# A two-layer diffusion mixer: tile order of the output projection's second round, the next layer's norm in fused passes, and the order of the first loads

## What was changed

Four things are changed.

1. The second round takes token tile 2 of blocks 6 and 7 first, whose weights are still in the two slots from round one, then blocks 0 to 5. Blocks 6 and 7 are no longer loaded and split a second time.
2. The next layer's norm becomes: VectorE one pass (x times `amul` times reciprocal root) into `n_t`, which now has a buffer for each channel tile; ScalarE one pass (add the shift, write `h_hi`); VectorE one pass ((n_t + shift) - `h_hi`, write `h_lo`). `n_h` is gone.
3. Layer 1's first block takes token tiles 0 and 1 together, channel tile by channel tile as they come, with the norm's sum for tile 2 in the middle.
4. In the prologue the tokens are loaded ahead of the first weight blocks, VectorE adds all eight squares so that the norm's sum needs three matmuls and not six, the first row of the modulation is copied before the last two additions, and the first `h_lo` passes are moved forward.

```diff
--- before.py
+++ after.py
@@ -66,6 +66,9 @@
 LATE = ([(0, 2 * KD + j) for j in range(KD)] + [(1, j) for j in range(2 * KD)],
         [(1, 2 * KD + j) for j in range(KD)])
 SLABS = 2
+HIGHS_AT = {1: (0, 1), 2: (2, 3), 3: (4, 5), 4: (6,), 5: (7,)}
+SCALED_AT = {1: (0, 1, 2), 2: (3,), 3: (4, 5), 4: (6,), 5: (7,)}
+LOWS_AT = {2: (0, 1), 3: (2,), 4: (3, 4), 5: (5,), 6: (6, 7)}
 NORM_TILES = ((0, 1, 2), (0, 1), (2,))
 NORM_COLS = (slice(0, T), slice(0, 2 * TILE), slice(2 * TILE, T))
 
@@ -132,13 +135,21 @@
         for j in range(KD):
             order += [(("Y", br, j), True, HALF_AT[br] + j)]
     order += [(("O", j), False, 68 + j) for j in range(KD)]
-    order += [(("O2", j), False, 68 + j) for j in range(KD)]
+    order += [(("O2", j), False, 68 + j) for j in range(KD - 2)]
     return order
 
 
 def tiles_of(name):
 
     return {"O": (0, 1), "O2": (2,)}.get(name[0], tuple(range(NT)))
+
+
+def last_tile(name):
+
+    return 1 if name[0] == "O" and name[1] < KD - 2 else NT - 1
+
+
+SECOND_ROUND = [("O", KD - 2), ("O", KD - 1)] + [("O2", j) for j in range(KD - 2)]
 
 
 ORDER = weight_order()
@@ -302,8 +313,7 @@
     n_sq = at("n_sq", [P, 2, T], F32, off_s + 4 * UNIT)
     n_rs = at("n_rs", [P, T], F32, off_s + 6 * UNIT)
     n_acc = at("n_acc", [P, T], F32, off_s + 3 * UNIT)
-    n_t = at("n_t", [P, 2, T], F32, off_y + 3 * UNIT)
-    n_h = at("n_h", [P, 2, T], F32, off_y + 5 * UNIT)
+    n_t = at("n_t", [P, KD, T], F32, off_y)
     x_res = at("x_res", [P, KD, T], F32, off_h + 8 * UNIT)
 
 
@@ -378,6 +388,12 @@
         block = ctx.enter_context(nc.Block())
         SEGMENTS = ((0, T_LAT, 0), (T_LAT, T, 1))
 
+        def norm_segments(part):
+
+            cols = NORM_COLS[1 + part]
+            cut = [(max(lo_, cols.start), min(hi_, cols.stop), which) for lo_, hi_, which in SEGMENTS]
+            return [seg for seg in cut if seg[0] < seg[1]]
+
 
         units = []
         units += [(k, 0, g) for k in ("diag", "vtok") for g in range(3)]
@@ -523,13 +539,15 @@
                 for t in tiles_of(name):
                     tile(l, name, t, kt, hi, lo)
 
-            def project_as_split(l, name, his, los, first, hi=h_hi, lo=h_lo, tiles=None):
+            def project_as_split(l, name, his, los, first, hi=h_hi, lo=h_lo, tiles=None, half_way=None):
 
                 n = place[l, name]
                 tiles = tiles or tiles_of(name)
                 pe.wait_ge(w_split, n + 2)
                 banks = {t: take(l, name, t) for t in tiles}
                 for k in range(KD):
+                    if half_way and k == KD // 2:
+                        half_way()
                     pe.wait_ge(his, first + (k + 1))
                     pe.wait_ge(los, first + (k + 1))
                     for t in tiles:
@@ -588,10 +606,17 @@
                                            skip_group_check=not first)
                 mm.then_inc(s_product, 1)
 
+            def first_norm_sum():
+
+                pe.wait_ge(n_add, KD)
+                for t in range(NT):
+                    mm = pe.matmul(ps[:, t, 0:TILE], ones, n_acc[:, cols_of(t)], start=True, stop=True)
+                mm.then_inc(n_sum, 1)
+
             def norm_sum(times):
 
                 first = 3 if times else 0
-                pe.wait_ge(n_add, (times + 1) * (KD - 1))
+                pe.wait_ge(n_add, KD + times * (KD - 1))
                 for t in NORM_TILES[times]:
                     pe.matmul(ps[:, first + t, 0:TILE], ones, n_acc[:, cols_of(t)], start=True, stop=False)
                 pe.wait_ge(n_sq_s, (times + 1) * KD)
@@ -619,7 +644,7 @@
             modulation_rows(0)
             modulation_rows(1)
             modulation_turned(0)
-            norm_sum(0)
+            first_norm_sum()
             modulation_turned(1)
             modulation_rows(2)
             modulation_rows(3)
@@ -818,11 +843,7 @@
                     project_as_split(l, ("A", 0, 0), n_hi, n_lo, 0)
                     project(l, ("A", 0, 1))
                 else:
-                    pe.wait_ge(n_hi, 2 * KD)
-                    pe.wait_ge(n_lo, 2 * KD)
-                    tile(l, ("A", 0, 0), 0)
-                    norm_sum(2)
-                    tile(l, ("A", 0, 0), 1)
+                    project_as_split(l, ("A", 0, 0), n_hi, n_lo, KD, tiles=(0, 1), half_way=lambda: norm_sum(2))
                     tile(l, ("A", 0, 1), 0)
                     tile(l, ("A", 0, 1), 1)
                     project_as_split(l, ("A", 0, 0), n_hi, n_lo, 2 * KD, tiles=(2,))
@@ -872,9 +893,9 @@
                         project_as_split(l, ("O", 0), o_hi, o_lo, l * KD, m_hi, h_hi)
                     else:
                         project(l, ("O", j), KD, m_hi, h_hi)
-                for j in range(KD):
-                    project(l, ("O2", j), KD, m_hi, h_hi)
-                    if j == 0 and l + 1 < DEPTH:
+                for i, name in enumerate(SECOND_ROUND):
+                    tile(l, name, 2, KD, m_hi, h_hi)
+                    if i == 0 and l + 1 < DEPTH:
                         norm_sum(1)
 
 
@@ -928,16 +949,16 @@
                 for r in range(0, P, 32):
                     sp.dma_start(dst[r:r + 32, 0:T_LAT], src[r ^ 32:(r ^ 32) + 32, 0:T_LAT]).then_inc(b_rot[m], 16)
 
-            group_load(0)
-            group_load(1)
-            weights_load(0, 0)
-            weights_load(0, 1)
-            group_load(2)
-            group_load(3)
+            for i in range(GROUPS):
+                group_load(i)
             for k in range(KD):
                 sp.dma_start(X[:, k, :], x_in[:, k, :]).then_inc(x_in_s[k], 16)
-            for i in range(GROUPS, 2 * GROUPS):
-                group_load(i)
+            weights_load(0, 0)
+            group_load(4)
+            group_load(5)
+            weights_load(0, 1)
+            group_load(6)
+            group_load(7)
             sp.dma_start(mask_in[:, :, :], masks).then_inc(mask_in_s, 16)
             for l in range(DEPTH):
                 for i, (name, half, index) in enumerate(ORDER):
@@ -1010,7 +1031,7 @@
                         pool.wait_ge(s_product, l * len(PRODUCT_ORDER) + ends[-1])
                     elif n >= 2:
                         before = ORDER[(n - 2) % NBLK][0]
-                        pool.wait_ge(*done((n - 2) // NBLK, before, tiles_of(before)[-1]))
+                        pool.wait_ge(*done((n - 2) // NBLK, before, last_tile(before)))
                     raw = w_raw[:, slot, 0:kt * P].rearrange("p (k c) -> p k c", k=kt)
                     pool.tensor_copy(w_hi[:, slot, 0:kt, :], raw).then_inc(w_hi_done, 1)
                     pool.wait_ge(w_hi_done, n + 1)
@@ -1032,12 +1053,12 @@
                 act.drain()
                 return act.activation(out, out, ACT.Exp, scale=-0.5)
 
-            def norm_square(times, k):
-
-                if k >= 2:
-                    act.wait_ge(n_add, times * (KD - 1) + (k - 1))
+            def norm_square(times, i, k):
+
+                if i >= 2:
+                    act.wait_ge(n_add, (times and KD + (times - 1) * (KD - 1)) + (i - 1))
                 cols = NORM_COLS[times]
-                act.activation(n_sq[:, k % 2, cols], X[:, k, cols], ACT.Square).then_inc(n_sq_s, 1)
+                act.activation(n_sq[:, i % 2, cols], X[:, k, cols], ACT.Square).then_inc(n_sq_s, 1)
 
             def norm_rstd(times):
                 if times == 1:
@@ -1055,7 +1076,7 @@
             act.wait_ge(eps_set, 1)
             for k in range(KD):
                 act.wait_ge(x_in_s[k], 16)
-                norm_square(0, k)
+                norm_square(0, k, k)
             norm_rstd(0)
 
             def first_affine():
@@ -1069,26 +1090,15 @@
                                        bias=mod[:, 0, k, which:which + 1],
                                        scale=amul[:, 0, k, which:which + 1])
                     act.drain()
-                    if k == 0:
-                        act.wait_ge(ada_mm, 2)
                     act.activation(h_hi[:, k, :], X[:, k, :], ACT.Copy).then_inc(n_hi, 1)
 
-            def affine(part, k):
-
-                n = (1 + part) * KD + k
-                act.wait_ge(n_xr, n + 1)
-                if k >= 2:
-                    act.wait_ge(n_lo, n - 1)
-                cols = NORM_COLS[1 + part]
-                for lo_, hi_, which in SEGMENTS:
-                    lo_, hi_ = max(lo_, cols.start), min(hi_, cols.stop)
-                    if lo_ < hi_:
-                        ins = act.activation(n_h[:, k % 2, lo_:hi_], n_t[:, k % 2, lo_:hi_], ACT.Identity,
-                                             bias=mod[:, 1, k, which:which + 1],
-                                             scale=amul[:, 1, k, which:which + 1])
-                ins.then_inc(n_aff, 1)
-                act.drain()
-                act.activation(h_hi[:, k, cols], n_h[:, k % 2, cols], ACT.Copy).then_inc(n_hi, 1)
+            def normed_high(part, k):
+
+                act.wait_ge(n_xr, (1 + part) * KD + k + 1)
+                for lo_, hi_, which in norm_segments(part):
```

(99 more changed lines are left out.)

## The computation

```python
mod = jax.nn.silu(cond) @ ada_w + ada_b
shift, scale, gate = jnp.split(mod, 3, axis=-1)
h = rms_norm(x, norm_g) * (1.0 + scale[:, None, :]) + shift[:, None, :]
qa, ffa, fba, ia, za, qb, kb, vb, zb, uc, zc, gts = jnp.split(h @ w_in, split_idx, axis=-1)
...   # gated recurrence (y_a), differential attention (y_b), Fourier mixing (y_c), gates g
merged = (g[:, :, 0] * (y_a @ w_br_a) + g[:, :, 1] * (y_b @ w_br_b)
          + g[:, :, 2] * (y_c @ w_br_c))
x_new = x + gate[:, None, :] * (merged @ w_out)
```

## Baseline

| | before |
|---|---|
| time, median of 3 runs (lowest to highest) | 3028.98 us (3028.39 to 3031.56) |
| profiled execution, its own time | 3024.75 us |
| its span in the profile | 3023.0 us |
| TensorE (PE) busy | 2949.8 us, 98% |
| VectorE (DVE) / ScalarE (ACT) / GpSimd (POOL) busy | 1719.8 / 1094.7 / 962.3 us |
| chain that ended last, share of TensorE | 90% |
| mean granted clock | 0.994 |

### Its profile

How to read it: one execution, slowest core, us unless ns; L and a number is a source line. 1 busy time by engine, 2 the same in 40 slices (tenths; PEclk the granted TensorE clock), 3 DMA queues, 4 the chain that set the end, 5 groups by cost and what they waited for, 6 DMA issues and landing times.

```text
span 3023.0 us, 45748 instructions
## 1 busy us (share of the span) xinstructions
PE 2949.8 (98%) x18800; PEld 2863.7 (95%) x18800; DVE 1719.8 (57%) x2147; ACT 1094.7 (36%) x2024; POOL 962.3 (32%) x664
## 2 busy tenths in 40 slices
PE   7999998999999999999989999999999999999999
PEld 3999998999999999999989999999999999999999
DVE  5645765666654577447267555755665455443561
ACT  5243354656543211111143344456565432112010
POOL 1211121111112587535442112111111117664445
PEclk9999999999999999999999999999999999999999
DMA  5011112111110345455321111111110104334443
GB/s 221 30 32 43 37 37 68 34 45 33 45 42 30 139 160 177 164 199 168 116 81 29 32 40 40 48 52 47 38 45 31 43 36 155 118 136 179 167 161 118
DMA packets 78592, 258.16 MB, mean 85 GB/s; under 512 B 9392, under 2 KB 18736, under 8 KB 76592
## 3 DMA queue, kind: packets, MB, share of 16 engines
q1 hardware_dynamic: 43536, 150.89, 15.2%
q10 hardware_dynamic: 34848, 104.34, 9.6%
HBM read 192.80 MB, written 54.00 MB: 82 GB/s over the span
## 4 chain that ended last, share of the span: by engine, by line
PE 90%; DVE 3%; ACT 2%; DMA 2%; POOL 1%; issue 1%; DVEq 1%; ACTq 1%; SPq 0%; POOLq 0%
PE ps L508 51%; PE ps L586 15%; PE ps L759 4%; PE ps L662 4%; PE ps L736 2%; PE ps L735 2%; PE ps L746 2%; PE ps L696 1%; PE ps L799 1%; DMA c_u<-y_keep 1%; POOL w_lo L996 1%; PE ps L801 1%; PE ps L719 1%; DVE b_kl L1924 1%; DMA X<-in_x_t 1%
## 5 line engine op out<-in xcount | busy, mean ns | idle before, releaser
L508 PE MATMUL ps<-h_hi,w_hi 128*128 128x384 f32 x2592 | 885.0, 341 | 11.1 <-DVE h_lo L1744 7.3
L1015 POOL CAST w_hi<-w_raw 128x1024 fp32r<-128x1024 f32 (+1 forms) x172 | 175.5, 1020 | 1887.2 <-PE ps L508 1859.3
L508 PE MATMUL ps<-h_hi,w_lo 128*128 128x384 f32 x2208 | 739.7, 335 | 0.0
L508 PE MATMUL ps<-h_lo,w_hi 128*128 128x384 f32 x2208 | 739.7, 335 | 0.0
L508 PEld LDWEIGHTS ps<-h_hi,w_hi 128*128 128x128 f32 x2592 | 488.6, 188 | 13.6 <-issue 12.6
L1017 POOL TENSOR_TENSOR w_lo<-w_raw,w_hi 128x1024 fp32r<-128x1024 f32 (+1 forms) x172 | 421.0, 2448 | 13.8
L508 PEld LDWEIGHTS ps<-h_hi,w_lo 128*128 128x128 f32 x2208 | 415.8, 188 | 1.3 <-issue 0.3
L508 PEld LDWEIGHTS ps<-h_lo,w_hi 128*128 128x128 f32 x2208 | 415.0, 188 | 0.0
L1946 DVE TENSOR_REDUCE stat<-ps 128x1 f32<-128x1152 f32 (+1 forms) x144 | 178.1, 1237 | 190.1 <-PE ps L736 189.3
L759 PEld LDWEIGHTS ps<-b_wt,b_v 128*128 128x128 f32 x1168 | 135.8, 191 | 24.1 <-ACT b_wt L1356 24.1
L759 PE MATMUL ps<-b_wt,b_v 128*128 128x128 f32 x1168 | 147.4, 279 | 8.5 <-ACT b_wt L1356 7.3
(11 more groups left out here) (309 smaller groups left out, 5918.7 us busy)
## 6 DMA issues: line engine op xcount, KB each, us to landing
w_raw<-in_w_full SPq DMA_DIRECT2D x144, 512.0 KB, 3.7
g_keep<-stage ACTq DMA_DIRECT2D x48, 576.0 KB, 2.8
g_ring<-g_keep SPq DMA_DIRECT2D x48, 576.0 KB, 4.1
ada_late<-in_ada_late ACTq DMA_DIRECT2D x32, 512.0 KB, 3.6
c_u<-y_keep ACTq DMA_DIRECT2D x24, 576.0 KB, 7.6
pair_raw<-in_w_full SPq DMA_DIRECT2D x24, 512.0 KB, 4.5
w_raw<-in_w_half SPq DMA_DIRECT2D x48, 256.0 KB, 3.0
ada_group<-in_ada_first SPq DMA_DIRECT2D x8, 1024.0 KB, 16.3
```

Of the source, the lines that this page charges most:

```text
L508: mm = pe.matmul(ps[:, bank, 0:TILE], w[:, slot, k, :], r[:, k, cols_of(t)], start=(k == 0 and i == 0), stop=(k == kt - 1 and i == 2))
L1015: pool.tensor_copy(w_hi[:, slot, 0:kt, :], raw).then_inc(w_hi_done, 1)
```

## Forecast, written ahead of the run

TensorE, busy for 98% of the span, was taken as the bound, so only its stalls could be won: about 10 us at the layer boundary plus 5 in the prologue, 15 us, giving 3014 us, range 3009 to 3021.

## On the chip

About level: a run takes 0.15% less time than it did.

| | before | after |
|---|---|---|
| median of 15 runs each | 3026.33 us | 3022.63 us |
| lowest to highest | 3024.32 to 3031.56 us | 3019.68 to 3024.80 us |
| ratio after / before, 95% interval | | 0.9985 [0.9978, 0.9991] |
| profiled execution, its own time | 3024.75 us | 3019.68 us |
| its span in the profile | 3023.0 us | 3017.9 us |

The kernel is faster by 3.7 us, and 15 us were forecast. The forecast started from 3028.98 us, the median of three runs of the kernel before; the median of 15 is 2.6 us lower, so part of the distance between 3014 and 3022.63 us is the starting point and not the change.

The account below looks back on a forecast made before the run.

Parts of the forecast that it names:

- the strongest way to win only 4 us: GpSimd's splits collide with VectorE's prologue additions and the boundary's fused passes: 3025 us, no change; chance of same 0.06.
- The 7.3 us stand goes, because the block takes channel tiles as they come: Layer boundary: TensorE's wait for the last h_lo, 7.3 us, should nearly all go.
- 1.7 us of slower clock go with it: Layer boundary: the slower 24 matmuls after the long stand, 5.86 against about 4.2 us, should nearly all be won.
- Half of the bank waits go: Layer boundary: of 2.9 us waiting for residual passes that free banks, 1.5 us counted as won.
- 1.4 us ahead of token tile 2 go: Layer boundary: TensorE's 1.4 us wait for a bank before token tile 2 goes with the earlier query products.
- 1 us for new waits on splits: Layer boundary: 1 us deducted from the gain for new waits on block splits.
- 5 us in the prologue: Prologue: modulation rows and ScalarE's scaling move forward by about 5 us, the first block's 2.19 us stand within that.
- Nothing later takes it back: After the prologue: its 5 us gain lasts to the end, because everything behind follows from TensorE.

Follow-up runs that it names:

- The prologue part alone: The kernel before with only part 4 of the change (token loads first, first norm's sum, order of VectorE's first passes): 3025.80 us, ratio 0.9996.
- the boundary part alone: The changed kernel with part 4 taken back, so the prologue is as before and parts 1 to 3 stay: 3022.75 us, ratio 0.9985.
- a second comparison: The changed kernel, unedited, timed again beside the kernel before in another set: 3023.33 us, ratio 0.9987.

## Review

### Why the prediction was wrong

**Main cause.** VectorE, and not TensorE, sets the end of the output projection's second round and the start of the next layer. Its work from the second residual pass to the last addition of squares took 40.7 us before (1508.6 to 1549.3) and 41.0 us after (1503.5 to 1544.5). Over the same stretch, from the end of round two's second tile to the norm's sum in layer 1's first block, TensorE has seven pieces of 24 matmuls to do, 29 us by an estimate from its 4.17 us for one piece, and the stretch took 43.8 us before and 43.8 us after (44.5 and 43.9 us in a second profile of each). The change moved and fused what hangs on VectorE, but took nothing off VectorE: it has sixteen norm passes of 128x768 in either kernel. They cost 28.7 us before and 31.3 us after, and the additions of squares among them 6.0 and 3.4 us, so 34.7 us both times. With nothing beside them the norm passes take about 1 us each. With GpSimd's weight splits of that round left out (the values of those tiles are then other ones) the kernel took 3009.22 us, 13 us below the changed one, and TensorE's waits at the boundary fell from 11.2 to 0.7 us. That shows what stretches the passes and what it costs. The forecast had named this collision with the splits as the strongest way to win only 4 us, with a chance of 0.06 for no clear change; at the boundary the runs bear this out.

**"The 7.3 us stand goes, because the block takes channel tiles as they come."** This is the step that failed, by 7 us: the stand, TensorE's wait before layer 1's first block, was 7.3 us before and is 7.2 us after. The step looked at `h_lo` alone. The block works on two token tiles at once and takes two of three rotating PSUM banks before its first matmul. The second bank is freed by the seventh residual pass, which VectorE reached at 1539.7 us, after 3.9 us of norm passes; TensorE started 0.2 us after that pass ended. With those passes moved behind the seventh residual pass, and the last two `h_lo` passes behind the eighth, the stand was 3.5 us and the time 3018.58 us. With two banks that nobody held, the stand moved to the norm's sum in the middle of the block (7.0 us) and the time did not fall clear of the kernel before (3025.97 us against 3027.50 us beside it, ratio 0.9994 [0.9985, 1.0003]). Several conditions are met at nearly the same late moment, because one engine meets them all.

**"1.7 us of slower clock go with it."** They stayed with the stand: the block's first 24 matmuls took 6.59 us after it, against 5.86 us before and 4.17 us in steady state. In the run with the stand cut to 3.5 us the granted clock from 1532 to 1552 us was 1.00, against 0.83 in the changed kernel.

**"Half of the bank waits go."** They did not. TensorE's waits for residual passes were 2.9 and 5.4 us in two profiles of the kernel before, and 3.8 and 3.7 us in two of the changed one; together with the stand they come to 10.2 and 11.0 us before, and to 11.0 and 10.9 us after. The forecast rightly expected the fused passes to be stretched by GpSimd's splits, but then counted as if VectorE would be ahead. Both norm passes read two tensors from SBUF; beside a split they take up to 3.1 us, while the residual pass, which reads one tensor from PSUM and one from SBUF, stays at 0.73 us (as at 1541.77 us in the kernel before, beside a split that ran from 1541.11 to 1544.06 us). The Trainium skill has in "SBUF — State Buffer", section "Who interferes with whom": "A DVE instruction with two SBUF inputs contends with a GpSimd instruction that reads SBUF". The traces agree: the scaled pass took 2.59 us on the mean with the splits of round two and 1.02 us without them. Fusing the passes changed neither their number on VectorE nor that they have two such inputs: the scaled pass went from 1.96 to 2.59 us on the mean, the `h_lo` pass from 1.64 to 1.37 us.

**"1.4 us ahead of token tile 2 go."** Right: the wait is absent from both profiles of the changed kernel, and both query products come early now. **"1 us for new waits on splits"** did not arise; that wait is 0.2 us as before. In all, the time from the norm's sum in round two to the first recurrence matmul of layer 1 was 99.3 and 100.0 us in two profiles of the kernel before and 97.5 and 97.8 us in two of the changed one. The boundary gave 2.0 us where 10 us were forecast.

**"5 us in the prologue."** Close in the traces: the second block starts at 65.2 and 65.0 us instead of 69.3 and 70.1, 4.6 us on the mean. The norm's sum took 3.75 us and not 7.2, and it began 1.3 us earlier, so of the 2.7 us by which the tokens arrive earlier (the first square starts at 16.21 us, before at 18.87) about half was lost again ahead of it. The 2.19 us stand in the first block was to go within this; it came back as three stands of 0.63, 0.74 and 0.95 us. The gain does not show so clearly in the times. The prologue part alone was 1.7 us faster by the medians (ratio 0.9996 [0.9987, 1.0004]), and the boundary part alone was as fast as the whole change (3022.75 and 3023.33 us; ratios 0.9985 and 0.9987), though its trace wins 2.0 us at the boundary. The intervals of these ratios are some 5 us wide, wider than what either part wins in the traces, so the times cannot divide the gain.

**"Nothing later takes it back."** Not supported. Up to the start of the last stage the changed kernel is ahead by 5.6 us on the mean of two profiles each, and its median time is ahead by 3.7 us in 15 runs each and by 4.6 us in a second comparison. Parts of the run that no edit touches differ by nearly as much: from the second block of layer 0 to the norm's sum in round two the kernel before took 1432.3 us in one profile and 1429.2 us in the other. The last stage of layer 1 took 253.8 and 258.6 us in two profiles of the kernel before, and 254.9 and 257.6 us in two of the changed one. The longer case has a stand of 3.9 us at its start and a granted clock of 0.92 from 2764 to 2806 us. It strikes the kernel before too, so it is no cost that only the change has. Over all runs, those with one edit included, five of six profiles with the new prologue had the 3.9 us stand, and one of three with the old one. Whether the new prologue makes it more frequent stays open, and so does the exact division of the 3.7 us between the two parts.

### What to carry to other kernels

When a wait is to be removed, ask for the time of every condition behind it (operands, the bank to write to, the next thing in the program order), and see which engine meets them; if it is one busy engine, meeting one condition another way only moves the wait to the next, as it did here with the free banks. A row of waits names one releaser; look at what that engine finished just before the waiter started. What helped was the order within the busy engine: a short pass which frees something, put ahead of long ones that nobody waits for yet, shortened the boundary by 5.2 us for three changed tables. What would help more is to take from the busy engine what slows it: the splits beside its passes cost 13.7 us.

### What the runs showed of the hardware

- A VectorE pass of 128x768 with two SBUF inputs takes 0.95 to 1.02 us alone and up to 3.1 us when a GpSimd split runs beside it. In the changed kernel three such passes started beside the subtraction of a split (starts 1518.85, 1529.65 and 1535.93 us, 3.07, 2.97 and 2.92 us long), and each ended 0.8 us after that subtraction did (ends 1521.11, 1531.80 and 1538.03 us), so most of a pass's undisturbed time came after it. GpSimd's cast also rises, from 1.04 to 1.8 us.
- A stand of TensorE of 3.5 us in the run with the residual pass moved left the granted clock at 1.00. A stand of 3.9 us in the last stage came with 0.92 over the 42 us around it, and the first matmul after it took 0.66 us instead of 0.41.
- In two executions of the unchanged kernel before, a load in layer 1's last stage landed 14.6 and 16.4 us after ScalarE began to wait for it, TensorE's stand was 1.7 and 3.9 us, the granted clock from 2764 to 2806 us 1.00 and 0.92, and the stage took 253.8 and 258.6 us. That the late load brings on the rest fits this order of events and was not tested by an edit.
